# Shifted copies by one transfer per 32 channels, convolution one chunk behind the projection, LayerNorm rows spread by one transfer a tile

### Which function is being tuned?

```python
def layer(x, prev_conv, prev_pool, ...):
    h = rmsnorm(x, norm1_g)
    z = h @ w_in                                  # D=1024 -> 5D: za, zg, zp, gate_a, gate_b
    a = za * jax.nn.sigmoid(zg)
    a, new_conv = causal_dwconv(a, prev_conv, conv_dw)     # width 31, per channel
    a = layernorm(a + conv_b, ln_g, ln_b)                  # over the 1024 channels
    a = jax.nn.silu(a) @ w_conv_out
    p, new_pool = multiscale_pool(zp, prev_pool, pos0)     # windows 2, 4, 8, 16
    p = einsum("btgc,gcd->btgd", p, w_pool) * pool_scale
    m = jax.nn.sigmoid(gate_a) * a + jax.nn.sigmoid(gate_b) * p
    x = x + m @ w_out
    ...                                           # then x = x + ConvFFN(rmsnorm(x))
```

### What does the change do?

Four things change together. First, `shifted` copies each 32 channels with one transfer to 128 partitions (row 4p+s of the target is channel p shifted by s) in place of four transfers to 32 partitions; the layout of the taps and of the mask for `dcv` follows, and the copies of chunks 0 and 1, half of which the GpSimd queue had issued, are all issued by SyncE. Second, TensorE does the convolution of chunk c-1, not c-2, behind the projections of chunk c; the last two come accordingly earlier. Third, the two LayerNorm rows of a tile lie side by side and are spread by one transfer. Fourth, the statistics and their application stand at other units.

```diff
-STAT_HOOKS = {2: (4, 5), 3: (4, 6)}
-APPLY_HOOKS = {2: (7, 8, 9, 10, 11, 12, 13, 14, 15, 16, 17, 18, 18, 19, 20, 21),
-               3: (8, 9, 11, 12, 13, 14, 15, 17, 18, 19, 20, 21, 23, 24, 25, 26, 27, 27, 28, 28, 29, 29, 30, 30)}
+STAT_HOOKS = {2: (2, 3), 3: (2, 4)}
+APPLY_HOOKS = {2: (5, 6, 7, 8, 9, 10, 11, 12, 13, 14, 15, 16, 17, 18, 19, 20),
+               3: (8, 9, 10, 11, 12, 13, 14, 15, 17, 18, 19, 20, 21, 23, 24, 25, 26, 26, 27, 27, 28, 28, 29, 29)}
...
 # TensorE, chunk loop: for c in range(2, NCH), behind za and zg of chunk c
-                if c > 2:
-                    ln_sums(c - 3)
-                conv(c - 2)
+                if c == 2:
+                    conv(0)
+                else:
+                    ln_sums(c - 2)
+                conv(c - 1)
+                if c == 2:
+                    ln_sums(0)
...
-            conv(6)
-            ln_sums(5)
+            ln_sums(6)
             for u, (d, t) in enumerate(mix_units(G)):
...
-                if u == 1:
-                    ln_sums(6)
+                if u == 0:
+                    conv(7)
                 if u == 2:
-                    conv(7)
-                if u == 4:
                     ln_sums(7)
...
+def starts(rows):
+    return bass.AP(tensor=rows.tensor, offset=rows.offset, ap=[list(rows.ap[0]), [1, 4]] + [list(d) for d in rows.ap[1:]])
...
     for q in groups:
-        for sh in range(4):
-            queue.dma_start(out=K.shift[c % 2][32 * sh:32 * sh + 32, q, 0:wid],
-                            in_=K.aful[c % 2][32 * q:32 * q + 32, 3 - sh:3 - sh + wid]).then_inc(landed.hit(key), 16)
+        queue.dma_start(out=K.shift[c % 2][:, q, 0:wid],
+                        in_=starts(K.aful[c % 2][32 * q:32 * q + 32, 0:wid])).then_inc(landed.hit(key), 16)
...
 # ScalarE, chunk loop
-                conv_out(c - 2)
+                if c == 2:
+                    conv_out(0)
+                conv_out(c - 1)
...
-            conv_out(6)
             for u, (d, t) in enumerate(mix_units(G)):
                 gate("gb", "b", "sgb", "pm", (g, l, d, t.idx), t.n, half=True)
-                if u == 2:
+                if u == 0:
                     conv_out(7)
...
 # GpSimd, ahead of the weights of chunk pair 2
             for c in (0, 1):
-                pool.wait_ge(S["fha"], (g, l, c))
-                ...
-                pool.wait_ge(S["glu"], (g, l, c, GROUPS[g].end))
-                shifted(P_, K.rinp[c], (g, l), K, GROUPS[g], c, (2, 3))
-            for c in (0, 1):
                 pool.wait_ge(K.rin[c], (g, l, c))
-                pool.wait_ge(K.rinp[c], (g, l))
...
 # SyncE
-                shifted(nc.sync, K.rin[c % 2], (g, l, c), K, G, c, (0, 1) if c < 2 else (0, 1, 2, 3))
+                shifted(nc.sync, K.rin[c % 2], (g, l, c), K, G, c, (0, 1, 2, 3))
...
-                for k in (0, 1):
-                    nc.sync.dma_start(out=K.lnab[:, k, t.lo:t.lo + t.n],
-                                      in_=spread(K.lns[p:p + 32, k, o:o + t.n])).then_inc(S[f"lnbc{t.idx}"].hit((g, l, k)), 16)
+                nc.sync.dma_start(out=K.lnab[:, 2 * t.lo:2 * t.lo + 2 * t.n],
+                                  in_=spread(K.lns[p:p + 32, 2 * o:2 * o + 2 * t.n])).then_inc(S[f"lnbc{t.idx}"].hit((g, l)), 16)
...
 # host
-    taps = taps.reshape(DEPTH, CJ, 4, NCH, 4, 32).transpose(0, 2, 5, 3, 1, 4).reshape(DEPTH, 128, NCH * CJ * 4)
+    taps = taps.reshape(DEPTH, CJ, 4, NCH, 4, 32)[:, :, ::-1].transpose(0, 5, 2, 3, 1, 4).reshape(DEPTH, 128, NCH * CJ * 4)
```

More of the change, by code:

```diff
@@ L175, in __init__ @@
             self.lnv = one.enter_context(nc.sbuf_tensor("lnv", [128, 664], F32))
-            self.lns = one.enter_context(nc.sbuf_tensor("lns", [128, 2, 664], F32))
+            self.lns = one.enter_context(nc.sbuf_tensor("lns", [128, 2 * 664], F32))
         self.act = sb("act", [128, NF, MAXT])
@@ L188, in __init__ @@
             self.ident = zero.enter_context(nc.sbuf_tensor("ident", [128, 128], F32))
+            self.band = zero.enter_context(nc.sbuf_tensor("band", [128, 32], F32))
         self.zext = [sb(f"zext{i}", [128, 15 + 1044 + NSEQ * 23]) for i in range(2)]
@@ L194, in __init__ @@
             self.shift.append(five.enter_context(nc.sbuf_tensor("shift1", [128, 4, awid], BF16)))
-        self.lnab = sb("lnab", [128, 2, MAXT], F32)
+        self.lnab = sb("lnab", [128, 2 * MAXT], F32)
         self.sfirst = sb("sfirst", [128, 4 * awid - 4 * MAXT])
@@ L209, in __init__ @@
         dma = lambda n: Sig(es.enter_context(nc.semaphore(n)), n, was.get(n), 16)
-        for n in [f"wload{i}" for i in range(NSLOT)] + [f"xpart{t}{k}" for t in range(2) for k in range(4)] + ["pin", "rin0", "rin1", "rinp0", "rinp1", "xin0", "xin1", "xin2", "yout0", "yout1", "yout2", "yold0", "yold1", "xnew0", "xnew1", "cin0", "cin1", "fin0", "fin1", "pout0", "pout1", "xain", "stin", "stfc", "stfp", "sfin", "lnbc0", "lnbc1", "lnbc2", "mout", "fout", "scopy"]:
+        for n in [f"wload{i}" for i in range(NSLOT)] + [f"xpart{t}{k}" for t in range(2) for k in range(4)] + ["pin", "rin0", "rin1", "xin0", "xin1", "xin2", "yout0", "yout1", "yout2", "yold0", "yold1", "xnew0", "xnew1", "cin0", "cin1", "fin0", "fin1", "pout0", "pout1", "xain", "stin", "stfc", "stfp", "sfin", "lnbc0", "lnbc1", "lnbc2", "mout", "fout", "scopy"]:
             self.s[n] = dma(n)
@@ L213, in __init__ @@
         self.rin = [self.s["rin0"], self.s["rin1"]]
-        self.rinp = [self.s["rinp0"], self.s["rinp1"]]
         self.xin = [self.s[f"xin{i}"] for i in range(3)]
@@ L397, in stat_parts, with stat_rows @@
     return ((6, 64, 0, 510),) + (((7, 32, 512, G.tiles[2].n),) if G.nt > 2 else ())
+def stat_rows(lns, m, o, n, k):
+    return lns[64:64 + m, 2 * o + k * n:2 * o + (k + 1) * n]
 def ahead_unit(t):
@@ L537, in conv @@
                     pe.wait_ge(K.rin[c % 2], (g, l, c))
-                    if c < 2:
-                        pe.wait_ge(K.rinp[c], (g, l))
                     for seg in t.segs:
@@ L875, in ln_work @@
                     for b, m, o, n in stat_parts(G):
-                        nc.scalar.activation(out=K.lns[64:64 + m, 1, o:o + n], in_=K.bank[b][0:m, 0:n], func=AF.Copy)
+                        nc.scalar.activation(out=stat_rows(K.lns, m, o, n, 1), in_=K.bank[b][0:m, 0:n], func=AF.Copy)
                         nc.scalar.activation(out=K.lnv[64:64 + m, o:o + n], in_=K.bank[b][0:m, 0:n],
@@ L885, in ln_work @@
                         act.wait_ge(S["lln"], (g, l, b))
-                        nc.scalar.activation(out=K.lns[64:64 + m, 0, o:o + n], in_=K.lnv[64:64 + m, o:o + n], func=AF.Exp,
+                        nc.scalar.activation(out=stat_rows(K.lns, m, o, n, 0), in_=K.lnv[64:64 + m, o:o + n], func=AF.Exp,
                                              scale=-0.5).then_inc(S["lsd"].hit((g, l, b)), 1)
@@ L1043, in past_a @@
             dve.wait_ge(K.rin[c % 2], (G.idx, l, c - 2))
-            if c < 4:
-                dve.wait_ge(K.rinp[c - 2], (G.idx, l))
             if not G.last:
@@ L1053, in dve_program @@
     dve.wait_ge(S["const"], "all")
-    for q in range(4):
-        ins = nc.vector.tensor_copy(out=K.mask[32 * q:32 * q + 32, :], in_=K.ident[32 * q:32 * q + 32, 32 * q:32 * q + 32])
-    ins.then_inc(S["mask"].hit("all"), 1)
     nc.vector.memset(K.hw[:], 0.0)
     nc.vector.memset(K.hx[:, :, 0:2], 0.0)
-    dve.wait_ge(S["mask"], "all")
     dve.wait_ge(S["pin"], "vecs")
@@ L1238, in ln_work @@
                         dve.wait_ge(S["lsd"], (g, l, b))
-                        B = K.lns[64:64 + m, 1, o:o + n]
-                        nc.vector.scalar_tensor_tensor(out=B, in0=B, scalar=-1.0, in1=K.lns[64:64 + m, 0, o:o + n], op0=ALU.mult,
+                        B = stat_rows(K.lns, m, o, n, 1)
+                        nc.vector.scalar_tensor_tensor(out=B, in0=B, scalar=-1.0, in1=stat_rows(K.lns, m, o, n, 0), op0=ALU.mult,
                                                        op1=ALU.mult).then_inc(S["lna"].hit((g, l, b)), 1)
@@ L1248, in ln_apply @@
                 i = (g, l, t.idx, c)
-                dve.wait_ge(S[f"lnbc{t.idx}"], (g, l, 1))
+                dve.wait_ge(S[f"lnbc{t.idx}"], (g, l))
                 if j >= 3:
@@ L1255, in ln_apply @@
                 u_ = K.lu[j % 3]
-                nc.vector.tensor_tensor(out=u_[:, 0:t.n], in0=K.cs[:, c, t.lo:t.lo + t.n], in1=K.lnab[:, 0, t.lo:t.lo + t.n],
+                nc.vector.tensor_tensor(out=u_[:, 0:t.n], in0=K.cs[:, c, t.lo:t.lo + t.n], in1=K.lnab[:, 2 * t.lo:2 * t.lo + t.n],
                                         op=ALU.mult).then_inc(S["lu"].hit(i), 1)
                 dve.wait_ge(S["lu"], i)
-                nc.vector.tensor_tensor(out=u_[:, 0:t.n], in0=u_[:, 0:t.n], in1=K.lnab[:, 1, t.lo:t.lo + t.n],
+                nc.vector.tensor_tensor(out=u_[:, 0:t.n], in0=u_[:, 0:t.n], in1=K.lnab[:, 2 * t.lo + t.n:2 * t.lo + 2 * t.n],
                                         op=ALU.add).then_inc(S["lu2"].hit(i), 1)
@@ L1381, in pool_program @@
     P_.memset(K.onesD[:], 1.0 / D)
```

(16 more changed lines are left out.)

### Where does the old version spend its time?

One profiled execution on the slowest core, in us unless ns is written; L12 is line 12 of the kernel. 1 busy time (PEld: TensorE's weight loads), 2 busy tenths in 40 slices (PEclk: granted clock), 3 DMA queues, 4 the chain that ended last, 5 costly groups with the idle time before them and its releaser, 6 DMA issues.

```text
span 2129.5 us, 39773 instructions; the slowest of 8 cores (2122.3 to 2129.5 us)
## 1 busy us (share of the span) xinstructions
PE 2053.4 (96%) x13366; PEld 1016.5 (48%) x13440; DVE 1265.7 (59%) x2355; ACT 875.8 (41%) x1749; POOL 426.1 (20%) x597
## 2 busy tenths in 40 slices
PE   6999999999999999999998999999999989999997
PEld 2444444444444444444554555555545545555553
DVE  4647487714647487643845568884256375788813
ACT  3344255512344255442345336552143442455512
POOL 1100034412000034402000004442020000144410
PEclk9999999999999999999999999999999999999998
DMA  7745444434745534457888435333388544263345
GB/s 158 164 98 89 85 71 74 77 72 101 158 90 102 90 63 80 87 128 147 212 188 171 66 60 93 64 67 77 57 160 176 104 95 80 44 111 62 58 81 97
DMA packets 83749, 215.92 MB, mean 101 GB/s; under 512 B 16640, under 2 KB 34816, under 8 KB 83200
## 3 DMA queue, kind: packets, MB, share of 16 engines
q0 software_dynamic: 41504, 139.31, 38.3%
q1 hardware_dynamic: 37696, 65.72, 12.2%
q10 hardware_dynamic: 4352, 8.36, 1.4%
HBM read 284.79 MB, written 16.78 MB: 142 GB/s over the span
## 4 chain that ended last, share of the span: by engine, by line
PE 89%; DVE 3%; DMA 3%; issue 2%; ACT 1%; SPq 1%; DVEq 0%; POOL 0%; ACTq 0%; POOLq 0%
PE bank L467 34%; PE bank L653 30%; PE bank L700 14%; PE bank L543 6%; PE bank L503 2%; PE bank L456 2%; DMA wslot<-w_in 1%; DVE h L1007 1%; DMA lnab<-lns 1%; DMA x<-tokens 1%; PE bank L560 0%; SPq L727 0%; DVE pm L1270 0%; DVE wsum L1256 0%; DVE x L1007 0%
## 5 line engine op out<-in xcount | busy, mean ns | idle before, releaser
L653 PE MATMUL bank<-h,wslot 128*128 128x512 bf16 x2742 | 604.6, 379 | 4.3
L467 PE MATMUL bank<-h,wslot 128*128 128x510 bf16 (+1 forms) x2976 | 584.9, 349 | 2.9 <-DVE pm L1270 2.0
L653 PEld LDWEIGHTS bank<-h,wslot 128*128 128x128 bf16 x2816 | 271.9, 98 | 323.6 <-issue 0.3
L467 PEld LDWEIGHTS bank<-h,wslot 128*128 128x128 bf16 x2976 | 268.7, 97 | 293.9 <-issue 22.1
L1321 DVE SCALAR_TENSOR_TENSOR accg<-bank,fw,accg 128x510 f32<-128x510 f32 (+1 forms) x440 | 293.9, 668 | 102.7 <-ACT accg L957 102.4
L700 PE MATMUL bank<-act,wslot 128*128 128x510 bf16 (+1 forms) x1760 | 339.6, 348 | 0.0
L1409 POOL TENSOR_TENSOR act<-acc,gl 128x510 bf16<-128x510 f32 (+1 forms) x220 | 246.3, 1120 | 398.7 <-ACT gl L939 350.7
L1321 DVE SCALAR_TENSOR_TENSOR acc<-bank,fw,acc 128x510 f32<-128x510 f32 (+1 forms) x440 | 292.9, 666 | 11.0 <-ACT acc L957 10.7
L743 ACT ACTIVATE sq<-x 128x510 bf16<-128x510 f32 (+1 forms) x181 | 99.1, 559 | 352.1 <-DVE x L1343 252.5
L772 ACT ACTIVATE sg<-bank 128x510 f32<-128x510 f32 (+1 forms) x240 | 125.6, 530 | 283.2 <-PE bank L467 226.9
L700 PEld LDWEIGHTS bank<-act,wslot 128*128 128x128 bf16 x1760 | 160.6, 98 | 159.7
(11 more groups left out here) (115 smaller groups left out, 1557.5 us busy)
## 6 DMA issues: line engine op xcount, KB each, us to landing
wslot<-w_up POOLq DMA_DIRECT2D x88, 512.0 KB, 6.3
wslot<-w_in POOLq DMA_DIRECT2D x80, 512.0 KB, 8.5
shift<-aext SPq DMA_DIRECT2D x224, 105.1 KB, 3.3
wslot<-w_down POOLq DMA_DIRECT2D x32, 512.0 KB, 7.4
shift<-aext SPq DMA_DIRECT2D x224, 65.6 KB, 2.5
wslot<-w_conv_out POOLq DMA_DIRECT2D x16, 512.0 KB, 9.1
wslot<-w_out POOLq DMA_DIRECT2D x16, 512.0 KB, 6.7
wslot<-w_down POOLq DMA_DIRECT2D x16, 384.0 KB, 7.7
```

Of the source, the lines that this page charges most:

```text
L467: ins = nc.tensor.matmul(K.bank[b][:, 0:t.n], lhsT=w[:, kc, 128 * cc:128 * (cc + 1)], rhs=src[:, kc, t.lo:t.lo + t.n], start=(kc == 0), st ...
L653: return nc.tensor.matmul(K.bank[b][:, 0:2 + t.n if one else 10 * NWIN], lhsT=w[:, kc, 128 * cc:128 * (cc + 1)], rhs=rhs, start=(kc == 0), ...
```

### How long did it take before?

| | |
|---|---|
| median of 3 runs | 2128.93 us (2127.42 to 2129.84) |
| span of the profiled execution | 2129.5 us (cores 2122.3 to 2129.5 us) |
| mean granted TensorE clock of the cores | 0.988 to 0.992 |
| TensorE busy | 2053.4 us, 96% |
| VectorE busy | 1265.7 us, 59% |
| ScalarE busy | 875.8 us, 41% |
| GpSimd busy | 426.1 us, 20% |
| chain that ended last | TensorE 89%, VectorE 3%, DMA 3% |
| DMA | 215.92 MB, mean 101 GB/s |

### What was expected?

TensorE was taken to bound the kernel, busy for 2053 of 2129.5 us. The terms were summed as 2129 - 8 - 7 - 2 + 5 = 2117 us, taken as 2118, range 2108 to 2132.

### What happened to the run time?

Run time went up by 1.9%.

The changed kernel takes 2170.18 us in the median (2167.59 to 2170.41 us undisturbed) against 2128.98 us before: a ratio of 1.0193, with a 95% interval of 1.0180 to 1.0207. It is slower by 41 us.

A forecast was written before the change was run, and what follows sets the result against it.

The forecast's parts named there:

- the eighth convolution: Second group, now one gate unit into mixing: TensorE waits 1 to 3 us a layer for its copies, minus 4 us in all.
- The size of the transfer: Copies of the eighth convolution, second group: four large ones issue sooner but move the same 1.7 MB, estimated 7 to 10 us.
- The way to slower that was named: Four-row copies landing 3 us later in every chunk: all 24 convolutions of chunks 2 to 7 wait, about 2145 us; slower 0.13.
- The wait for cs: Mixing stage: 2.46 us wait and slow products go in both layers, 7 us; two 1.0 us second-group waits go, 2 us.
- The wait for pm: Mixing stage, second group: earlier statistics and one transfer for two shorten two LayerNorm stops by 4 us each, 8 in all.
- The sum: Whole kernel: 2129 - 8 - 7 - 2 + 5 = 2117 us, taken as 2118.
- a denser row of applications: LayerNorm applications at units 8 to 15 without a gap: gives back perhaps 1 us.

### Why was the prediction wrong?

**The main cause.** The prediction was 2118 us, faster; the kernel takes 2170 us. The convolution of the second group was moved one chunk closer to its input, and the copies that it reads are not there in time. TensorE waits 37.1 us for them, 34.4 us of it in the second group, and runs some of the products behind the longer stops at the lower clock. With the convolution put back two chunks behind the projections (and sums, statistics and applications with it) that wait is 0.8 us, and the ratio to the kernel before falls from 1.0193 to 1.0065. With it put back in the second group alone it falls to 1.0047. With the order kept as changed, but only half of the columns copied for chunks 2 to 7 of the second group, the wait for these chunks falls from 27.1 to 3.6 us (median of the eight cores) and the ratio to 1.0034: what is late is the bytes, against a deadline one chunk sooner.

**The step that failed.** The prediction let only the eighth convolution wait, 1 to 3 us a layer, 4 us in all, since it was moved into the mixing stage. The deadline that it took there was near the truth: 7.5 us from the complete input, where TensorE came 7.9 us after the first issue. The wait was too low even so: 3.99 and 4.59 us. The larger error is that no deadline was worked out for the other chunks. The convolutions of chunks 1, 3 and 5 waited 13.7 us in the first layer and 12.1 us in the second. The numbers were in the profile of before: for chunk 3 of the second group the input was complete at 1032.1 us, the last copy was issued at 1043.8 us, and the convolution in whose place its own would now stand started at 1042.9 us. For this chunk the fewer issues take 3.3 us and not 11.6 us (5.4 to 7.3 us for most others), and that moves the last issue, but not the landing of the bytes: 20 us from first issue to last landing in the changed kernel.

**The size of the transfer.** The prediction took 7 to 10 us for the 1.7 MB of one chunk and named no row for it. No chunk from 2 on was that quick in the second group of the changed kernel: from first issue to last landing they took 10.9 to 20.6 us over all cores, 11.8 and 12.4 us for the eighth on the slowest. The longest, chunk 3 of the first layer, travelled among weight loads of 512 KB and the stores of y; with half of its bytes its stop was still 3.6 us where it had been 6.8 us (median of the cores). Other traffic is the likely rest, but no run took it away. The Trainium skill, page "DMA: Bandwidth & Descriptors", section "Issuing engines are not separate DMA queues", says that transfers from all issuing engines run on the same 16 DMA engines and interleave. The trace is in line with it: between 1022 and 1062 us the copies of SyncE, the stores of ScalarE and the loads of GpSimd all took long to land, 9.9, 11.0 and 10.2 us in the median.

**The way to slower that was named.** The prediction gave 2145 us if the large copies landed 3 us later in every chunk, and laid this to their form. The form was not it. With the old copies in the new order the kernel takes 2184.99 us, with 48.3 us of waits for them. The large copies save 15 us there, by shorter waits in the first group (4.4 us, not 18.4 us, median of the cores); in the second group the waits are much the same with either form (33.2 us large, 29.9 us small). In the old order the large copies are neutral (ratio 1.0006 with the order and the two spread transfers put back).

**The wait for cs.** TensorE waited for the normalized result of the convolution (cs) that ScalarE makes. This wait was to vanish for 9 us, the slow products behind it counted in. It did vanish: 6.9 us of waits before, none now. This step held.

**The wait for pm.** TensorE waits for the pool product's input (pm) while VectorE waits for the LayerNorm rows. The prediction gave back 8 us in the second group, from statistics two units earlier and one spread transfer in place of two. The wait as a whole grew from 13.9 to 15.0 us: in the second group it fell, but only from 12.8 to 10.5 us, and in the first it rose from 1.1 to 4.6 us. The statistics are earlier, but the single transfer lands later. The first tile had both rows 5.3 us after the first issue in the first group and has them after 6.8 us now; in the second group it is 8.5 us where it was 5.8 us (first layer). This eats most of the lead in the second group: the large stops are 4.24 and 3.22 us, and were 4.63 and 5.01 us. In the first group the application was moved up with the statistics, and its stop in the first layer grew from 0.55 to 2.5 us. With two transfers put back alone the kernel took 2165.13 us and pm cost 12.0 us. With the old order alone put back the ratio was 1.0065 and pm cost 19.1 us; with the two transfers put back as well it was 1.0006 and pm cost 12.9 us.

**The sum.** The prediction's own terms give 2115 us and not 2117: it added the 1 us that a denser row of applications was to give back. That does not bear on the outcome. From the ratios: the earlier convolution with its units costs 1.3% (1.0193 against 1.0065, 27 us), the single spread 0.3 to 0.6% (6 to 13 us), the large copies nothing. Within the 27 us the first group may have gained about 4 us. The ratios do not show this beyond their intervals; in the traces the second group starts 4.5 us sooner when only the first group has the earlier convolution (977.7 against 982.2 us, median of the cores).

### What carries over to other kernels?

Before a consumer is moved closer to its producer, write down for every repetition of the loop when its input is complete, when the last byte lands and when it would now be read; in the busiest stage, not in the mean. A repetition that does not wait may be spared only by the stop of the one before. A landing time counts from the end of the whole batch under the traffic of that moment, and fewer issues do not shorten it where the bytes are the limit. Where the first of several results is what somebody waits for, one large transfer for each may be slower than two small ones.

### What did the runs show of the hardware?

A spread of two rows of a tile over 128 partitions lands later as one transfer of 510 KB than as two of 255 KB, though the bytes are the same. SyncE's issues in the first group, first before (two tiles, two transfers each) and then in the changed kernel:

```profile
161.75 4.01 SPq L1530 DMA_DIRECT2D lnab<-lns  x4
```

```profile
156.08 1.19 SPq L1531 DMA_DIRECT2D lnab<-lns  x2
```

The views of the DMA issues give the medians to landing, for the kernel before, the changed one, and the changed one with the old order and the two spread transfers put back:

```profile
lnab<-lns SPq DMA_DIRECT2D x16, 255.0 KB, 5.2
```

```profile
lnab<-lns SPq DMA_DIRECT2D x8, 510.0 KB, 8.2
```

```profile
lnab<-lns SPq DMA_DIRECT2D x16, 255.0 KB, 4.9
```

A median counts each transfer from its own issue. From the first issue to both rows of the first tile it was 5.3 us with two transfers and 6.8 us with one. The reason is open. The transfers of both tiles are now issued within 1.2 us, where they were spread over 4 us, and may share the engines; but the first tile still lands 2.0 us ahead of the second (162.9 and 164.9 us), where it was 2.5 us (167.0 and 169.5 us). No run took this apart. The Trainium skill, page "DMA: Bandwidth & Descriptors", section "Rules for kernel authors", advises to coalesce many small transfers into one large one, and says that under 64 KB the overhead is most of what one pays. The transfers here were above that size. Coalescing the shifted copies fourfold paid in the changed order (2170.18 against 2184.99 us), and there in the first group, where they went from 66 KB to 262.5 KB; coalescing the spread from 255 KB to 510 KB cost time (ratio 1.0065 against 1.0006).

The stops are dear beyond their length: behind a stop of 9.21 us the next 128 products of a convolution took 6.97 us and not 4.38 us, at a granted clock of 0.62, a mixture of the 1.2 and the 2.4 GHz level, and even one of 2.02 us was followed by 6.07 us, at 0.72. Behind one of 0.81 us they took 4.38 us, at the full clock.
